# The first six gate and up tiles of both FFNs multiplied from the unnormalised residual

## The edit

For norms 0 and 3, ScalarE and VectorE write gain times the unnormalised residual, split into high and low, into `raw_x` as the residual tiles are finished. Two more columns at the front hold gain and bias. TensorE multiplies the first six items from it, the first of eight channel tiles ahead of the norm's last sums. Columns 0 and 1 of each product are the weights times gain and times bias; `fix` adds minus the mean times the first, multiplies by rstd, and the second enters as a bias in silu and in the product with up. The first pair's sum is taken inside the norm, and the splits of the six items' weights are placed ahead of the projection's last output tile or ahead of the mean. The normalised residual is still computed, for the later items and for the next residual. Other norms only carry the mean with its sign turned.

```diff
+RAW_NORMS = (0, 3)
...
+        if name in ("w_out", "conv_out") and i == KT - 1 and (0, 3)[name == "conv_out"] in RAW_NORMS:
+            soon = after(("gate0", 0) if name == "w_out" else ("gate1", 0), AT_ONCE - 1)
         rests = name == "w_out" and i == KT - 1 or name == "conv_out" and i < 3 or i >= FT - 1 and name[:-1] in ("gate", "up")
         paced = min(free, max(soon, paced + (0 if rests else PACE.get(name, 2))))
...
+        def raw_linear(e, *items):
+            t = NORM_T[e] + 2
+            r_, b_ = raw_x[NORM_T[e]]
+            seen = raw_seen(e)
+            def hi(k):
+                pe.wait_ge(rx_lo, seen + k + 1)
+                for item in items:
+                    if k == 0:
+                        bank(lin_bank[item], (sum_done, STEP[item] + 1))
+                        pe.wait_ge(*chunks[item].hi)
+                    nc.tensor.matmul(ps[:, lin_bank[item], 0:2 * t], hi_part(chunks[item], k * P, (k + 1) * P),
+                                     r_[:, k].rearrange("p h t -> p (h t)"), start=(k == 0), stop=False)
+            hi(0)
+            norm_squares(e)
+            for k in range(1, KT):
+                hi(k)
+            for item in items:
+                wait_lo(chunks[item])
+                for k in range(KT):
+                    if item is items[0]:
+                        pe.wait_ge(rx_b, seen + k + 1)
+                    last = nc.tensor.matmul(ps[:, lin_bank[item], 0:t], lo_part(chunks[item], k * P, (k + 1) * P), b_[:, k],
+                                            start=False, stop=(k == KT - 1))
+                last.then_inc(lin_full, 1)
...
-            if e < 4:
+            if e < 4 and e not in RAW_NORMS:
                 for step in ((ln_var, e + 1), (ln_sd, e + 1), (ln_rstd, e + 1), (ln_t, KT * e + 1)):
                     pe.wait_ge(*step)
                     stay_busy(7, BUSY)
...
             steps = [(f"{n}{layer}", f) for f in range(FT) for n in ("gate", "up")]
-            linear(*steps[:AT_ONCE])
+            if (0, 3)[layer] in RAW_NORMS:
+                raw_linear((0, 3)[layer], *steps[:AT_ONCE])
+            else:
+                linear(*steps[:AT_ONCE])
...
             nc.scalar.activation(square[:, k, 0:t], norm_tile(e, k), ACT.Square).then_inc(ln_sq, 1)
+            if e in RAW_NORMS:
+                r_, b_ = raw_x[t]
+                gain = col("norm_g", NORM_PARAM[e] * KT + k)
+                if k == 0:
+                    nc.scalar.copy(r_[:, :, 0, 0:2], gain_bias(e))
+                nc.scalar.mul(r_[:, k, 0, 2:], norm_tile(e, k), gain).then_inc(rx_hi, 1)
+                if k < KT - 1:
+                    raw_b(e, k)
...
+        def total_pair(layer, f):
+            c, b, t = COPY[f"gate{layer}", f], lin_bank[f"gate{layer}", f], NORM_T[3 * layer + 1]
+            w, o = (t + 2, 0) if (0, 3)[layer] in RAW_NORMS and f < RAW_PAIRS else (t, 2)
+            dve.wait_ge(lo_out, c + 2)
+            nc.vector.tensor_tensor(sum_f[:, (2 * f) % 4:(2 * f) % 4 + 2, o:o + w], ps[:, b:b + 2, 0:w],
+                                    half[:, half_at(c):half_at(c) + 2, 0:w], ALU.add).then_inc(sum_done, 2)
...
             t = NORM_T[e]
+            if e in RAW_NORMS:
+                raw_lo(e, KT - 1)
+                upto(after(BEHIND[e], AT_ONCE - 1), dve)
             dve.wait_ge(ln_mean, 2 * e + 1)
...
                 if k >= 2 and e < 4:
                     parts(k - 2)
+            if e in RAW_NORMS:
+                total_pair(e // 3, 0)
             if e < 4:
                 for k in range(KT):
                     dve.wait_ge(ln_y, KT * e + k + 1)
...
                 if m >= 3:
                     square_sum(e, m - 2)
+                if m and e in RAW_NORMS:
+                    raw_lo(e, m - 1)
...
+        def raw_lo(e, k):
+            t = NORM_T[e]
+            r_, b_ = raw_x[t]
+            dve.wait_ge(rx_hi, raw_seen(e) + k + 1)
...
+            nc.vector.scalar_tensor_tensor(out=r_[:, k, 1, 2:], in0=norm_tile(e, k), scalar=col("norm_g", NORM_PARAM[e] * KT + k),
+                                           in1=r_[:, k, 0, 2:], op0=ALU.mult, op1=ALU.subtract).then_inc(rx_lo, 1)
...
+            def fix(f):
+                pair = sum_f[:, (2 * f) % 4:(2 * f) % 4 + 2, :]
+                for n in range(2):
+                    u_ = pair[:, n, 2:2 + t]
+                    done = mark(nc.vector.scalar_tensor_tensor(out=u_, in0=mean[:, 0:t], scalar=pair[:, n, 0:1], in1=u_,
+                                                               op0=ALU.mult, op1=ALU.add))
+                dve.wait_ge(dve_step, done)
+                nc.vector.tensor_tensor(pair[:, :, 2:2 + t], pair[:, :, 2:2 + t],
+                                        rstd[:, 0:t].unsqueeze(1).broadcast_to([P, 2, t]), ALU.mult).then_inc(fix_ok, 1)
             for f in range(FT):
-                total_pair(f)
+                if f or not raw:
+                    total_pair(layer, f)
+                if raw and f < RAW_PAIRS:
+                    dve.wait_ge(sum_done, STEP[f"up{layer}", f] + 1)
+                    fix(f)
                 upto(linear_ahead[STEP[f"gate{layer}", f]], dve)
                 product(f)
```

More of the change, by code:

```diff
@@ L209, in build @@
     assert o + n <= actb_o
-    half, half_o, _ = sb("half", [P, 4, TX])
+    half, half_o, _ = sb("half", [P, 4, TX + 2])
     o_odd, o, n = sb("o_odd", [DH, 2, P], F32, half_o)
@@ L278, in build @@
     h_b = over("h_b", [P, FT * TX], BF16)
+    raw_x = {}
+    for _t in (TX, TM):
+        r_, o, n = sb(f"raw_x_{_t}", [P, KT, 2, _t + 2], F32R, x_o + 4 * 11 * 2 * TX)
+        raw_x[_t] = r_, sb(f"raw_x_b_{_t}", [P, KT, _t + 2], BF16, o + n)[0]
+        assert o + n + 2 * KT * (_t + 2) <= x_o + 4 * FT * 2 * TX
     h_f = over("h_f", [P, 4, TX])
-    sum_f = over("sum_f", [P, 4, TX])
+    sum_f = over("sum_f", [P, 4, TX + 2])
     silu_f = over("silu_f", [P, 2, TX])
@@ L328, in build @@
         "ln_t", "ln_y", "ln_hi", "ln_lo", "ln_b", "diag_ok", "taps_full")
+    rx_hi, rx_lo, rx_b, fix_ok = sem("rx_hi", "rx_lo", "rx_b", "fix_ok")
     silu_ok, h_ok, h_hi, h_lo, sig_ok, glu_ok, conv_ok, out_done = sem(
@@ L638, in linear @@
                 last.then_inc(lin_full, 1)
+        def raw_linear(e, *items):
[22 more added lines that the diff above has]
+                last.then_inc(lin_full, 1)
         FIRST = {"w_out": 0, "gate0": 1, "conv_gate": 2, "conv_out": 3, "gate1": 4}
         def ready(name, i, k):
+            if name in FIRST and FIRST[name] - 1 in RAW_NORMS and i == RAW_PAIRS:
+                pe.wait_ge(ln_lo, (FIRST[name] - 1) * KT + k + 1)
             if i:
@@ L659, in ready_b @@
             name, i = item
+            if name in FIRST and FIRST[name] - 1 in RAW_NORMS and i == RAW_PAIRS:
+                pe.wait_ge(ln_b, (FIRST[name] - 1) * KT + k + 1)
             if i:
@@ L811, in outputs @@
             norm_share(e, KT - 2)
-            norm_squares(e)
+            if e not in RAW_NORMS:
+                norm_squares(e)
         outputs("w_out", 0)
@@ L850, in build, with raw_seen, gain_bias @@
     TAP_BANK = (7, 5)
+    RAW_PAIRS = AT_ONCE // 2
+    def raw_seen(e):
+        return KT * RAW_NORMS.index(e)
+    def gain_bias(e):
+        g, n, at = COLS["norm_g"][0], COLS["norm_g"][1], NORM_PARAM[e] * KT
+        return cols[:, g:g + 2 * n].rearrange("p (two k) -> p k two", two=2)[:, at:at + KT, :]
     def taps_sum(c):
@@ L873, in build @@
     NORM_STEP = {e: STEP[name, 0] for name, e in NORM_OF.items()}
+    assert COLS["norm_b"][0] == COLS["norm_g"][0] + COLS["norm_g"][1]
     def norm_tile(e, k):
@@ L1129, in norm_square, with raw_b @@
             nc.scalar.activation(square[:, k, 0:t], norm_tile(e, k), ACT.Square).then_inc(ln_sq, 1)
+            if e in RAW_NORMS:
[6 more added lines that the diff above has]
+                    raw_b(e, k)
+        def raw_b(e, k):
+            t = NORM_T[e]
+            nc.scalar.mul(raw_x[t][1][:, k, 2:], norm_tile(e, k), col("norm_g", NORM_PARAM[e] * KT + k)).then_inc(rx_b, 1)
         def norm(e):
@@ L1133, in norm @@
             act.wait_ge(ln_sums, 2 * e + 1)
-            nc.scalar.copy(mean[:, 0:t], ps[:, 6, 0:t]).then_inc(ln_mean, 1)
+            nc.scalar.mul(mean[:, 0:t], ps[:, 6, 0:t], -1.0).then_inc(ln_mean, 1)
             nc.scalar.activation(rstd[:, 0:t], ps[:, 6, 0:t], ACT.Square).then_inc(ln_mean, 1)
+            if e in RAW_NORMS:
+                raw_b(e, KT - 1)
             act.wait_ge(ln_var, e + 1)
@@ L1170, in scalar_program @@
                         act.wait_ge(glu_ok, c - 1)
-                    nc.scalar.activation(silu_f[:, c % 2, :], sum_f[:, (2 * c) % 4, :], ACT.Sigmoid,
+                    nc.scalar.activation(silu_f[:, c % 2, :], sum_f[:, (2 * c) % 4, 0:TX], ACT.Sigmoid,
                                          bias=col("conv_b_in", KT + c)).then_inc(sig_ok, 1)
@@ L1185, in scalar_program @@
             t = NORM_T[3 * layer + 1]
-            base = layer * FT
+            base, raw = layer * FT, (0, 3)[layer] in RAW_NORMS
```

(52 more changed lines are left out.)

## What the kernel has to compute

```python
def layer_norm(x, g, b, eps=1e-5):
    mu = jnp.mean(xf, axis=-1, keepdims=True)
    var = jnp.mean(jnp.square(xf - mu), axis=-1, keepdims=True)
    y = (xf - mu) * lax.rsqrt(var + eps)
    return (y * g.astype(jnp.float32) + b.astype(jnp.float32)).astype(x.dtype)

def swiglu(x, w_gate, w_up, w_down):
    return (jax.nn.silu(x @ w_gate) * (x @ w_up)) @ w_down

    for layer in range(DEPTH):          # 2: mixer, then Conformer convolution
        ...
        x = layer_norm(ALPHA * x + y, norm_mix_g[layer], norm_mix_b[layer])
        f = swiglu(x, ffn_w_gate[layer], ffn_w_up[layer], ffn_w_down[layer])
        x = layer_norm(ALPHA * x + f, norm_ffn_g[layer], norm_ffn_b[layer])
```

## Baseline

| | before |
|---|---|
| median of 3 runs | 599.53 us (599.25 to 599.73) |
| the profiled execution | 598.95 us |
| its span on the slowest core | 597.2 us |
| PE busy | 522.2 us (87%) |
| VectorE (DVE) busy | 456.3 us (76%) |
| ScalarE (ACT) busy | 362.8 us (61%) |
| DVE in the chain that ended last | 41% |
| the line that splits `w_lo` (L398) in that chain | 16% |

### Profiler output for the unedited kernel

The page is one execution under the profiler, slowest core; times in us unless marked ns, Lnnn a source line. Parts: engine busy times, 40 slices in busy tenths (PEclk is TensorE's granted clock), DMA queues, the critical chain, the costliest instruction groups (busy, mean ns, idle before and its releaser), DMA issues.

```text
span 597.2 us, 11592 instructions; the slowest of 8 cores (588.9 to 597.2 us)
## 1 busy us (share of the span) xinstructions
PE 522.2 (87%) x4404; PEld 456.1 (76%) x4404; DVE 456.3 (76%) x957; ACT 362.8 (61%) x677; POOL 77.2 (13%) x103
## 2 busy tenths in 40 slices
PE   5999999869799896999998998797778699997894
PEld 4557897756566596998897997797668699897893
DVE  3663403686756687999996797899987889999695
ACT  4453415578567566677775856633427578887763
POOL 5100000232611310445200000003000000000000
PEclk9999999999798999999998999999899799999998
DMA  7970464776100384688898594353341639999751
GB/s 228 247 248 1 143 147 106 167 156 202 37 2 1 106 263 197 215 275 276 269 316 303 173 321 181 106 176 86 129 140 38 176 118 320 323 346 328 255 183 35
DMA packets 39843, 109.61 MB, mean 184 GB/s; under 512 B 3667, under 2 KB 14803, under 8 KB 39619
## 3 DMA queue, kind: packets, MB, share of 16 engines
q1 hardware_dynamic: 39040, 106.41, 55.9%
q0 software_dynamic: 640, 2.09, 1.2%
q10 hardware_dynamic: 108, 0.38, 0.2%
HBM read 108.26 MB, written 0.60 MB: 182 GB/s over the span
## 4 chain that ended last, share of the span: by engine, by line
DVE 41%; PE 33%; issue 12%; ACT 10%; DMA 3%; SPq 0%; POOL 0%; ACTq 0%; DVEq 0%
DVE w_lo L398 16%; PE ps L629 8%; PE ps L537 5%; PE ps L563 4%; PE ps L636 4%; ACT w_hi L389 3%; DVE late_lo L398 3%; DVE conv_y L1477 2%; PE ps L545 2%; DVE conv_odd L1477 2%; PE ps L740 2%; DVE sum_f L1532 2%; DVE h_f L1539 2%; PE ps L726 2%; PE ps L569 2%
## 5 line engine op out<-in xcount | busy, mean ns | idle before, releaser
L398 DVE TENSOR_TENSOR w_lo<-w_raw,w_hi 128x1024 bf16<-128x1024 f32 x78 | 94.3, 1227 | 24.5 <-ACT w_hi L389 24.2
L389 ACT CAST w_hi<-w_raw 128x1024 fp32r<-128x1024 f32 (+1 forms) x85 | 86.5, 1036 | 18.2 <-PE ps L636 10.9
L398 DVE TENSOR_TENSOR w_lo<-late_raw,w_hi 128x1024 bf16<-128x1024 f32 x75 | 90.9, 1222 | 2.9 <-ACT w_hi L389 2.9
L629 PE MATMUL ps<-act_r,w_hi 128*128 128x320 f32 (+1 forms) x480 | 85.2, 318 | 2.9 <-DVE q_f L1272 2.0
L389 ACT CAST w_hi<-late_raw 128x1024 fp32r<-128x1024 f32 x75 | 77.4, 1042 | 3.8 <-PE ps L636 3.7
L629 PEld LDWEIGHTS ps<-act_r,w_hi 128*128 128x128 f32 (+1 forms) x480 | 71.0, 187 | 3.7 <-DVE q_f L1272 2.4
L629 PE MATMUL ps<-act_r_m,w_hi 128*128 128x256 f32 x352 | 53.4, 293 | 2.4 <-DVE act_r_m L1414 1.6
L629 PE MATMUL ps<-h_r,w_hi 128*128 128x320 f32 (+1 forms) x304 | 49.3, 313 | 6.6 <-ACT w_hi L389 6.2
L1644 POOL TENSOR_SCALAR_AFFINE_SELECT diag<-cols 128x512 f32<-128x512 f32 (+2 forms) x36 | 31.2, 901 | 162.2 <-PE ps L825 113.1
L629 PEld LDWEIGHTS ps<-h_r,w_hi 128*128 128x128 f32 x304 | 44.5, 201 | 8.2 <-ACT w_hi L389 7.6
L629 PEld LDWEIGHTS ps<-act_r_m,w_hi 128*128 128x128 f32 x352 | 46.2, 193 | 2.9 <-issue 1.9
(11 more groups left out here) (244 smaller groups left out, 1054.0 us busy)
## 6 DMA issues: line engine op xcount, KB each, us to landing
w_raw<-in_weights SPq DMA_DIRECT2D x94, 512.0 KB, 5.8
late_raw<-in_weights SPq DMA_DIRECT2D x88, 512.0 KB, 5.7
w_raw<-in_x_t SPq DMA_DIRECT2D x8, 512.0 KB, 5.6
nbias<-bias_scratch SPq DMA_DIRECT2D x6, 512.0 KB, 11.1
w<-in_w SPq DMA_DIRECT2D x1, 1024.0 KB, 8.9
nbias_late<-bias_scratch SPq DMA_DIRECT2D x2, 512.0 KB, 17.0
nbias<-bias_scratch SPq DMA_DIRECT2D x8, 112.0 KB, 9.1
res<-in_x_own POOLq DMA_DIRECT2D x1, 640.0 KB, 8.6
```

Source lines behind the costliest of these rows:

```text
L389: nc.scalar.copy(out, raw).then_inc(hi_done, 1)
L398: e.tensor_tensor(lo_part(c, 0, c.cols), raw, hi_part(c, 0, c.cols), ALU.subtract).then_inc(c.lo[0], 1)
L629: nc.tensor.matmul(ps[0:m, b, 0:2 * t], hi_part(c, o_, o_ + m), x(k)[0], start=(k == 0), stop=False)
```

## Expected

The prediction took VectorE to bound the kernel: 599.5 us plus 10.8 us of added VectorE instructions minus 6 us absorbed in gaps gave 604.3 us. It forecast 604.0 us, range 598.3 to 608.5, with a chance of 0.71 for slower.

## On the chip

Run time went up by 2.9%.

| | before | after |
|---|---|---|
| median of the timed runs | 599.63 us (599.25 to 601.56, 4 runs) | 617.49 us (614.22 to 617.82, 4 runs) |
| the profiled execution | 598.95 us | 617.63 us |
| its span on the slowest core | 597.2 us | 615.9 us |
| PE busy | 522.2 us | 533.0 us |
| VectorE (DVE) busy | 456.3 us | 467.8 us |

The changed kernel is slower: the ratio of its time to that of the kernel before is 1.0287, 95% interval 1.0263 to 1.0312, 17.9 us by the medians.

What follows compares the result with a forecast made beforehand.

Steps and rivals of the forecast that it cites:

- VectorE bounds the kernel, and TensorE's early start hastens nothing that VectorE waits for: Both FFNs: VectorE is busy without a gap, so TensorE starting some 5 us earlier in each by itself gains nothing.
- The added VectorE instructions cost 10.8 us: Both norms and FFNs: low parts and three pairs' operations add 6.0 us in the first, some 4.8 us in the second.
- About 6 us of it fits into gaps: Around both norms: VectorE's idle time, 0.8 and 1.8 us at the first, absorbs 6 of the 10.8 us in both together.
- The correction was priced by its instructions only: First FFN, three pairs: two operations of 0.32 us and one of 0.48 us each, 3 x 1.12 us; second scaled by columns.
- The way to the other side, that loads restart earlier and the gaps close,: Both norms: earlier loads close VectorE's gaps, each FFN ends 1 us earlier, 597.5 us; chance of faster 0.19.

## Review

### Why the prediction was right in direction and wrong in size

The prediction was 604.0 us, with 598.3 to 608.5 as its range; the kernel took 617.49 us.

**VectorE bounds the kernel, and TensorE's early start hastens nothing that VectorE waits for.** Right in its result, and nearly so in its reason. With only TensorE's part of the change left (low parts on ScalarE, no correction, splits and sums in their old order), the first raw product started at the mean instead of 4.7 us behind it, and the stretches from the means through both FFNs moved by 0.2 us at most. There TensorE's products also ended late. With only the correction left out they ended early too, and those stretches became 4.4 us shorter, about the 4.5 us of weight splits that the change had moved out of them. But VectorE did have small waits there: before the change it was idle 0.9 and 1.0 us for ScalarE ahead of the first product and the next split of each FFN. Without the correction these waits were gone, and a new one of 1.0 us had come in each norm, ahead of the first pair's sum. So the early products, with the sum taken earlier, bought at most about 1 us for each FFN, and the new wait used it up; the runs don't part the two. In both FFN bodies VectorE is busy 14.00 of 14.00 and 24.00 of 24.00 us, before and after.

**The added VectorE instructions cost 10.8 us.** Right in size. The correction's own instructions (kept but written where nobody reads them, against left out) cost 3.5 and 3.1 us. With splits and sums back in their old order, the stretches of the sums ahead of the means were still 2.2 and 1.5 us longer than before, by seven low parts each. Together that is 10.3 us.

**About 6 us of it fits into gaps.** This step failed: the instructions cost 10.3 of the 10.8 us, so 0.5 us was absorbed and not 6. The prediction read VectorE's idle time at the norms from a window and counted it as room. In the eight sums ahead of each mean the idle time stayed as it was, 2.40 and 2.30 us at the first and 2.28 and 2.21 us at the second, while the stretches grew by 4.4 and 3.8 us. What idle time there is stands between dependent steps: sums, mean, rstd, ScalarE's loop over the tiles. An instruction in front of that chain delays all of it, and one behind it finds the gap already over.

**The correction was priced by its instructions only.** This is the term that was missing. With the correction left out the kernel took 604.55 us, 12.9 us less than with it; with its instructions kept and its result unread, 611.45 us. So 6.0 of the 17.9 us lost are waiting (5.9 us by the stretches): ScalarE's silu, which before needed only the pair's sum, now needs the correction. The first silu's table load of 1.28 us, which before ran while VectorE split weights, stands behind that wait too. VectorE was idle 1.83 us ahead of the first product, in both FFNs, and 0.55 and 0.58 us ahead of the next split, for a cast that ScalarE does after silu; with the result unread these waits were gone. The Trainium skill's page "ScalarE: Activation LUTs" (What ACT_TABLE_LOAD costs) gives about 1283 ns for such a load, and the traces agree with 1.28 us; it adds about 1380 ns of drain, which does not appear here, as silu begins 1.30 us after the load does.

**The way to the other side, that loads restart earlier and the gaps close,** did not come about: over 243 to 253 us the loads moved 52 GB/s and VectorE was busy for 7.28 us, where the kernel before had 289 GB/s and 9.10 us.

**The main cause of the 17.9 us** is therefore what the change put on VectorE's in-order program: the correction, 12.9 us (12.5 by the stretches that it touches; 6.9 as instructions, 6.0 as waiting for what now stands behind it), and the low parts, 3.7 us. The new order of the work is not the cause: two weight splits for each norm cost 4.5 us ahead of the means, and without the correction 4.4 us came back behind them. With splits and sums back in their old order the whole kernel took 616.25 us, 1.2 us less than the changed one and no more than the noise allows.

What is left goes in the main with TensorE's granted clock. Each mean came 0.9 and 0.8 us later after the last sum. At the first norm TensorE had stood idle 2.34 us for that sum, and its norm sums then ran at a clock of 0.50 over 230.4 to 232.4 us, 0.74 us for a pair of them in place of 0.43; one of eight cores before the change and all eight after it show this. The old order alone is no cure: four of its eight cores still show it. At the second norm the changed kernel's cores show half the clock for 1.0 to 2.5 of the last 2.5 us ahead of the mean, the kernel before for at most 1.1. Fillers that brought the clock back to 1.00 behind the first mean gained 0.9 us there, nothing behind the second, and cost 4.1 us in all. Down projection 0 takes 43.1 us in place of 41.9 where 3.4 us of it run at half the clock, on three cores before and seven after. By the stretches of the median core all of this adds up to 20.0 us; the time moved by less, in part because the slowest core of the kernel before already had the long down projection.

Not settled: which part of the change brings the half clock into down projection 0 more often. One core showed it without the correction, three with the fillers, six with TensorE's part alone. The last of these took 602.86 us, an interval of -0.2% to +0.7% around the kernel before, with 1.9 us more before the change's first instruction, where the cores of one execution lie up to 6.6 us apart. Nor was a kernel run in which the table load is taken out of silu's wait.

### What to carry to other kernels

Before moving work off an engine's wait, look at who waits for that wait: if the next engine arrives from its own work with no idle time, an earlier start is worth next to nothing, and the instructions that pay for it on the bounding engine are paid nearly in full. Idle time between dependent steps is not room for more work. An algebraic correction that stands between a product and its activation must be priced twice, by its instructions and by what the activation's engine, its table load and its later casts were hidden behind until then.

### What the runs showed of the hardware that was not expected

- Which of silu's waits holds up its table load. In the changed kernel silu waits for the pair's sum and for the correction, and its load started at 248.19 us, behind the correction. With the wait for the correction taken out the load ran at 240.94 us, ahead even of the sum at 241.03. The second FFN shows the same: 498.81 us, directly behind the correction, against 490.23 us. So the wait for the sum did not hold up the load and the one for the correction did. It is written second; whether the order in which they are written decides it was not tried.
- The correction's instructions stretch while GpSimd works. Timeline of the changed kernel's core 7 in the third pair, where GpSimd's selects run beside them; in the first pair the same two groups took 0.67 and 0.49 us. In the run with the old order GpSimd's selects also fell on the first pair, and there they took 1.20 and 0.80 us:

```profile
256.69 2.47 POOL L1762 TENSOR_SCALAR_AFFINE_SELECT diag<-cols 128x512 f32<-128x512 f32 x4 [11.68 <-PE ps L646]
256.92 1.26 DVE L1650 SCALAR_TENSOR_TENSOR sum_f<-mean,sum_f 128x160 f32<-128x160 f32 x2
258.21 0.80 DVE L1653 TENSOR_TENSOR sum_f<-sum_f,rstd 128x320 f32<-128x320 f32 x1
```

- 32 fillers of 128 columns took 3.63 us at a granted clock of 0.52 (core 7, 228.58 to 232.20 us); in the kernel before 16 of them took 1.05 us at 1.00.
